# Letting GpSimd scale the residual stream as soon as it is normalized, in a two-layer decoder step on one NeuronCore

## What was changed

GpSimd no longer waits for `m_ready` ahead of the products and sums on x; only `normed` and its own counts hold it (and, for i = 1, `prep_read`). In VectorE's stream the wait for x_ready of i = 0 and the two copies into last_ln move from the second down unit of the first feed-forward to the place just ahead of split(1, 1), in front of that feed-forward.

```diff
                                             (ln_gT[:, 1], ln_bT[:, 1]))):
                     if i == 1:
                         pool.wait_ge(prep_read, l * 2 + 2)
-
-                    pool.wait_ge(m_ready, l * (3 * DT + 2) + (DT, 2 * DT, 3 * DT + 2)[i])
                     wide = lambda a: a[:, m:m + 1].broadcast_to([P, T])
                     for m in range(DT):
                         pool.wait_ge(normed, l * (3 * DT) + (i * DT + m + 1))
...
                             negative_lambda()
                         if i == 1:
                             finish_vector(between[0])
-                        if i == 1 and f == 0:
-                            dve.wait_ge(x_ready, l * (3 * DT) + DT)
-                            own.did(dve.tensor_copy(last_ln[:, 0], ln_gT[:, 2]))
-                            own.did(dve.tensor_copy(last_ln[:, 1], ln_bT[:, 2]))
                         if i == 3 and f == 0:
                             softplus()
...
                 modulate_samples(1, 4, 4)
                 split_input(0, 4, 4)
 
+                dve.wait_ge(x_ready, l * (3 * DT) + DT)
+                own.did(dve.tensor_copy(last_ln[:, 0], ln_gT[:, 2]))
+                own.did(dve.tensor_copy(last_ln[:, 1], ln_bT[:, 2]))
                 split(1, 1)
                 feed_forward(0, G1, [G1, S2])
                 norm(0, S2, SC2, [IN + 1])
```

## What the kernel has to compute

```python
h = modulate(x, s1, sc1)                    # x * (1 + scale) + shift
x = layer_norm(ALPHA * x + 0.5 * (1.0 + g1)[:, None] * swiglu(h, ffn1_wgu, ffn1_wdown), ln_g[0], ln_b[0])
h = modulate(x, s2, sc2)
proj = jnp.einsum('bld,de->ble', h, w_in)
...
mix = jnp.einsum('ble,ed->bld', jnp.concatenate([y_pool, y_lru], axis=-1), w_out)
x = layer_norm(ALPHA * x + (1.0 + g2)[:, None] * mix, ln_g[1], ln_b[1])
h = modulate(x, s3, sc3)
x = layer_norm(ALPHA * x + 0.5 * (1.0 + g3)[:, None] * swiglu(h, ffn2_wgu, ffn2_wdown), ln_g[2], ln_b[2])
```

## Baseline

| | |
|---|---|
| median of 3 runs | 1070.15 us (1068.2 to 1073.18) |
| profiled execution | 1073.18 us, span 1071.6 us |
| TensorE busy | 1009.3 us, 94% of the span |
| VectorE, ScalarE, GpSimd busy | 628.8, 552.5, 129.5 us |
| mean granted TensorE clock | 0.977 |
| HBM | 218 GB/s over the span |

### Profiler output for the unedited kernel

How to read it: one execution, slowest core, us unless ns; L and a number is a source line. 1 busy time by engine, 2 the same in 40 slices (tenths; PEclk the granted TensorE clock), 3 DMA queues, 4 the chain that set the end, 5 groups by cost and what they waited for, 6 DMA issues and landing times. The chain is left out here.

```text
span 1071.6 us, 25209 instructions
## 1 busy us (share of the span) xinstructions
PE 1009.3 (94%) x9660; PEld 976.5 (91%) x9660; DVE 628.8 (59%) x909; ACT 552.5 (52%) x642; POOL 129.5 (12%) x195
## 2 busy tenths in 40 slices
PE   5799999998998999999969999999899899999996
PEld 3699999997996999999959999999798889999995
DVE  1465545547797655556455555465669875555555
ACT  1566564335674756553237655443448466565332
POOL 5140000003200730000006000000050051000000
PEclk8699999999999999999989999999999999999998
DMA  9898856797679496655678886497947966665521
GB/s 289 269 269 240 235 158 213 245 308 270 240 259 323 134 240 185 181 168 183 205 238 235 238 233 190 139 312 269 311 148 284 329 191 180 190 182 169 186 70 41
DMA packets 279222, 234.46 MB, mean 219 GB/s; under 512 B 7327, under 2 KB 240921, under 8 KB 279122
## 3 DMA queue, kind: packets, MB, share of 16 engines
q1 hardware_dynamic: 277040, 229.70, 69.2%
q0 software_dynamic: 1792, 2.54, 0.9%
q10 hardware_dynamic: 306, 1.12, 0.3%
HBM read 232.06 MB, written 1.78 MB: 218 GB/s over the span
## 5 line engine op out<-in xcount | busy, mean ns | idle before, releaser
L832 DVE TENSOR_TENSOR w_lo<-raw,w_hi 128x2048 fp32r<-128x2048 f32 x156 | 361.7, 2320 | 254.9 <-ACT w_hi L667 254.4
L418 PE MATMUL bank<-m_hi,w_hi 128*128 128x264 f32 x1664 | 476.2, 286 | 9.0 <-DVE w_lo L832 5.3
L419 PE MATMUL bank<-m_lo,w_hi 128*128 128x264 f32 x1664 | 473.4, 284 | 0.0
L420 PE MATMUL bank<-m_hi,w_lo 128*128 128x264 f32 x1664 | 472.8, 284 | 0.0
L667 ACT ACTIVATE w_hi<-raw 128x2048 fp32r<-128x2048 f32 x156 | 298.2, 1911 | 158.8 <-PE bank L420 103.0
L418 PEld LDWEIGHTS bank<-m_hi,w_hi 128*128 128x128 f32 x1664 | 314.8, 189 | 12.1 <-issue 6.8
L419 PEld LDWEIGHTS bank<-m_lo,w_hi 128*128 128x128 f32 x1664 | 315.0, 189 | 0.1
L420 PEld LDWEIGHTS bank<-m_hi,w_lo 128*128 128x128 f32 x1664 | 313.8, 189 | 0.0
L418 PE MATMUL bank<-h_hi,w_hi 128*128 128x264 f32 x672 | 192.1, 286 | 0.0
L420 PE MATMUL bank<-h_hi,w_lo 128*128 128x264 f32 x672 | 191.0, 284 | 0.0
L419 PE MATMUL bank<-h_lo,w_hi 128*128 128x264 f32 x672 | 190.9, 284 | 0.0
(11 more groups left out here) (180 smaller groups left out, 651.3 us busy)
## 6 DMA issues: line engine op xcount, KB each, us to landing
raw<-in_ffn_wgu_dram SPq DMA_DIRECT2D x168, 512.0 KB, 5.0
ada_raw<-in_w_ada_dram SPq DMA_DIRECT2D x72, 1024.0 KB, 8.7
raw<-in_ffn_wdown_dram SPq DMA_DIRECT2D x48, 512.0 KB, 3.5
raw<-in_ffn_wdown_dram SPq DMA_DIRECT2D x48, 384.0 KB, 4.2
raw<-in_w_in_dram SPq DMA_DIRECT2D x24, 512.0 KB, 9.9
raw<-in_w_out_dram SPq DMA_DIRECT2D x16, 384.0 KB, 3.9
raw<-in_w_out_dram SPq DMA_DIRECT2D x8, 256.0 KB, 3.5
x_rows<-in_x_prompt_dram ACTq DMA_DIRECT2D x1, 1024.0 KB
```

Source lines behind the costliest of these rows:

```text
L418: pe.matmul(out, hi, r_hi, start=start, stop=False)
L419: pe.matmul(out, hi, r_lo, start=False, stop=False)
L420: mm = pe.matmul(out, lo, r_hi, start=False, stop=stop)
L832: dve.tensor_tensor(w_lo[:, slot], raw[:, slot], w_hi[:, slot].bitcast(F32), ALU.subtract)\
```

## Timing with the edit

Run time went up by 1.5%.

The change makes the kernel slower: the changed kernel's median is 1088.26 us (1086.84 to 1091.44), that of the kernel before on the same chips 1071.66 (1068.2 to 1074.2), and the ratio is 1.0152 with a 95% interval of 1.0121 to 1.0182, or 13 to 20 us. The profiled execution of the changed kernel spans 1091.2 us, 19.6 more than that of before.

What follows compares the result with a forecast made beforehand. The prediction took VectorE's chain at the four norms, where TensorE pauses, as the bound. 2 x 4.6 + 2 x 4.4 = 18.0 us on the 1070.15 us median gave 1088 us, range 1071 to 1098.

Steps and rivals of the forecast that it cites:

- The bound: At the four norms inside the layers, each 0.1 us of VectorE before TensorE's restart is 0.1 us of TensorE.
- Turns, one by one: At the norms GpSimd gets in after each VectorE operation: 0.77 us against 0.347, 0.43 us each; chance 0.68.
- keep the turn: Rival at the norms: VectorE's run is held only once, 0.45 us; 1072 us in all; chance 0.15.
- the strict turn: Rival at the norms: both operations' full durations exclude each other, 1.05 us a turn; 1100 us in all; chance 0.07.
- The sum at a norm: First m_lo 2.9 to 3.0 us late; TensorE's delay 4.6 us after the feed-forward, 4.4 us after mixing.
- The clock: TensorE's longer pause at the feed-forward norm drops its clock to half: 1.6 us of work lost, delay 4.6 instead of 3.2.
- Adds nothing after mixing: At the norm after mixing the low clock costs nothing: unit one ends by 876.3, the late second unit starts at 876.4.
- The layers' start: GpSimd's earlier work on x, VectorE's moved x_ready wait and the two moved copies cost nothing.
- The cover of 12 us: In layer 1, split(1,1) begins 12 us after x is ready, so the moved x_ready wait costs nothing.
- the rival: The new x_ready wait bites if GpSimd is late in layer 1: up to 9.4 us more, 1097 us; chance 0.03.
- The total: Two norms at 4.6 us and two at 4.4 add 18.0 us; 1088 us against the median.

Runs made afterwards that it cites:

- the halves: Changed kernel with each GpSimd product and sum on x cut into two of 132 columns; 1080.50 us, 1.0072 of the kernel before.
- write-only kernel: Changed kernel with GpSimd's products and sums on x left out except in one column, constant fills in their place; 1073.29 us, 1.0005 of the kernel before.
- warm kernel: Changed kernel with twelve extra 128-column matmuls on TensorE ahead of the restart at the norms; 1087.40 us, 1.0131 of the kernel before.
- free at the mixing norm: Changed kernel with the m_ready wait back for i = 1 only, GpSimd free at the norm after mixing; 1085.35 us, 1.0100 of the kernel before.
- changed again: The changed kernel itself, run once more beside later experiments; 1091.09 us, 1.0136 of the kernel before.
- wait at norms: Changed kernel with the m_ready wait back for i = 1 and 2 only; 1074.16 us, 1.0002 of the kernel before.
- Wait everywhere: Changed kernel with the m_ready wait back for all three inputs, the x_ready wait still early; 1093.41 us, 1.0187 of the kernel before.

## Afterwards

### Why the prediction was right

**The bound.** Right: VectorE's chain at the norm sets TensorE's restart. 3.0 us on the chain were 3.0 us on the restart (L925 to the restart 3.66 us before, 6.59 after).

**Turns, one by one.** Right, and the step that carried most. It was read from single contended pairs, and the back-to-back case, which no row had shown, came out at 0.765 to 0.775 us against 0.77. VectorE does not keep the turn, and the strict turn of 1.05 us does not occur either. The spacing without GpSimd is 0.335 us, (255.25 - 252.91) / 7, and not 0.347, which is the duration of all seven divided by seven; the price of 0.43 us comes out the same. That VectorE pays for one instruction's rest is shown by the halves. That the reading matters is shown by the write-only kernel on GpSimd's side (fills go on under VectorE's operations, reads don't); on VectorE's side only fills too short to cost anything were run.

**The sum at a norm.** One term was too small: the small sample operation behind L925 is held for 0.43 us (it lasts 0.66 against 0.23), not 0.3. The rest came as written: two z*rstd pass freely, then five and the first m_lo pay 0.43 each, and the first m_lo is 3.0 us late, for a forecast of 2.9 to 3.0. First m_lo 258.75 against 258.65, restart 258.81 against 258.8, last m_lo 264.18 against 264.1. The delay at the norm after the feed-forward was put at 4.6 us; A grew by 4.5 and 5.2. After mixing it was put at 4.4; B grew by 4.5 in both layers. The second unit started at 891.59, behind the row copies, as forecast.

**The clock.** It fell at all four norms. After the feed-forward the sum has 3.2 us without it and 4.6 with it; in layer 0 the warm kernel has 3.3 (37.25 against 33.95) and the changed one 4.5. So its share was put at 1.4 us and is 1.2. The 0.6 us above the forecast in layer 1 go with a longer low clock: there it was at half already 2 us ahead of the restart. "Adds nothing after mixing" held in this profile (194.66 against 194.64 with the clock kept up), but narrowly: TensorE stood still for only 0.05 and 0.19 us between the first unit and the second. Where the clock was at half already 0.8 to 1.6 us ahead of the restart, that unit ended behind the copies, and B came out at 195.22 and 195.51 (free at the mixing norm) and 195.36 (changed again, layer 0), 0.6 to 0.9 us more. With the copies early the clock counts there too. So this step held here and does not hold in general.

**The layers' start.** Right: wait at norms is 1.0002. The cover of 12 us in front of split(1,1) was 11.5 us in the profile. Wait everywhere shows what the loss of the cover costs: split(1,1) is late by 8.4 us in layer 0, and TensorE loses some 10 us in each layer, where the rival named up to 9.4 us for one.

**The total.** 18.0 us were forecast, 16.6 measured (13 to 20). The four norms add 18.7 in the profile, where the whole span grew by 19.6. The stretches outside them move both ways: behind the layer boundary the changed kernel gained 1.2 us (217.25 against 218.44 from L925 to the next mean matmul), and from the mean matmul to L925 at the second norm of layer 1 it lost 1.7. It isn't the clock, whose mean there is 0.97 in both kernels for the first piece and 0.87 before, 0.89 after for the second, but the time in which TensorE stands still (9.2 and 7.9 us in the first, 2.0 and 3.6 in the second); why it differs is open. That the timed total lies 1.4 us from the forecast is in part luck, as these pieces move by as much.

**The steps that missed** in the sum are the two small ones above, the hold of the sample operation and the clock after mixing. Larger ones were in the expectations: I took TensorE's shorter pause with the halves as harmless to the clock, I took a GpSimd operation of half the columns to last half as long, and I let the m_lo pay for turns that ScalarE's pace covers.

### What to carry to other kernels

When VectorE runs a chain of operations with two SBUF inputs, a GpSimd operation that reads SBUF gets in after each of them, and each pays for the rest of one GpSimd instruction (0.43 us on 0.335 here). So where that chain holds up TensorE, GpSimd's start belongs behind it, even if its operands are ready earlier: behind the whole chain it cost nothing (1.0002), behind the point where ScalarE paces the chain next to nothing (1.0022). A wait that looks needless in the dependence graph may be the one thing that keeps two engines apart: before removing it, look at what the waiting engine will run beside. The price of a contended pair could be read off the trace of before, where the two met off the critical path.

### What was not expected of the hardware

The turn of the two engines is shorter than the two recorded durations together: 0.77 us for operations of 0.43 and 0.62 us alone. The changed kernel's product z*rstd of 254.84 ends at 255.68; at its 0.42 us alone it ran from 255.26, 0.14 us ahead of the recorded end of the GpSimd product that held it (254.60 + 0.80 = 255.40). Cutting a GpSimd operation to half its columns takes its recorded duration from 0.62 to 0.41 us only.

And TensorE's pauses alone do not tell whether the granted clock falls. With the halves it fell to the 1.2 GHz level behind a pause of 1.54 us that followed another of 1.54; before, it stayed at 1.00 behind the single pause of 1.19 us. Even the last two pauses don't decide it. The same place at the first norm of layer 0, in the kernel before and then in wait at norms, TensorE and the stretch:

```profile
252.11 1.08 PE L439 MATMUL bank<-ada_raw,cT 128*32 128x128 f32 x32 [0.86 <-DMA ada_raw<-in_w_ada_dram]
254.81 1.08 PE L439 MATMUL bank<-ada_raw,cT 128*32 128x128 f32 x32 [1.62 <-DMA ada_raw<-in_w_ada_dram]
...
254.00:256.00 2.00, 1.19 (x33) 1.00 1.10 349
```

```profile
253.59 1.94 PE L462 MATMUL bank<-ada_raw,cT 128*32 128x128 f32 x32 [1.55 <-DMA ada_raw<-in_w_ada_dram]
...
254.00:256.00 2.00, 2.00 (x34) 0.50 1.10 348
```

Behind pauses of 0.86 and 1.62 us the clock stayed up; behind 0.80 and 1.55 us it fell to half. What decides between the two is open. In the changed kernel, whose pause in front of the restart is 2.6 to 4.2 us, it was at half in the first unit at all four norms, and again in the second profile of it (pauses of 2.8 to 4.2 us).
